# A two-block transformer layer kernel: the transposes back of the rotated q and k rows stand two units behind their unit instead of one

**Profiler page.** The page is one execution under the profiler, slowest core; times in us unless marked ns, Lnnn a source line. Parts: engine busy times, 40 slices in busy tenths (PEclk is TensorE's granted clock), DMA queues, the critical chain, the costliest instruction groups (busy, mean ns, idle before and its releaser), DMA issues. The chain is left out here.

```text
span 2316.5 us, 29448 instructions
## 1 busy us (share of the span) xinstructions
PE 2130.0 (92%) x10799; PEld 1786.8 (77%) x10799; DVE 1226.4 (53%) x1815; ACT 864.5 (37%) x1562; POOL 905.0 (39%) x624
## 2 busy tenths in 40 slices
PE   6999988778997899999999978889999999999997
PEld 5788877668786688888877756768888888888886
DVE  4443504867426743434389897678995245201232
ACT  4333225555213434343444544237775122000112
POOL 2222331332225888888841653220000333333234
PEclk9999999879999999999999998999999999999999
DMA  4111311011212122222264534200000111111131
GB/s 155 37 46 45 82 55 24 14 46 37 84 54 91 37 55 64 73 64 73 73 234 148 186 96 164 92 28 1 1 1 28 42 55 37 55 46 46 55 119 73
DMA packets 181823, 157.43 MB, mean 68 GB/s; under 512 B 27588, under 2 KB 147120, under 8 KB 181552
## 3 DMA queue, kind: packets, MB, share of 16 engines
q1 hardware_dynamic: 163904, 119.05, 17.4%
q10 hardware_dynamic: 17776, 36.51, 4.3%
HBM read 134.03 MB, written 21.50 MB: 67 GB/s over the span
## 5 line engine op out<-in xcount | busy, mean ns | idle before, releaser
L1108 POOL TENSOR_SCALAR w_hi<-w_raw 128x1024 fp32r<-128x1024 f32 x91 | 105.7, 1162 | 949.3 <-issue 902.0
L1227 PE MATMUL gemm<-h_hi,w_hi 128*128 128x512 f32 x1072 | 423.6, 395 | 8.5 <-POOL h_lo L1137 4.6
L1229 PE MATMUL gemm<-h_hi,w_lo 128*128 128x512 f32 x1072 | 419.1, 391 | 0.0
L1228 PE MATMUL gemm<-h_lo,w_hi 128*128 128x512 f32 x1072 | 419.0, 391 | 0.0
L1227 PEld LDWEIGHTS gemm<-h_hi,w_hi 128*128 128x128 f32 x1072 | 202.6, 189 | 53.1 <-issue 8.1
L1229 PEld LDWEIGHTS gemm<-h_hi,w_lo 128*128 128x128 f32 x1072 | 202.3, 189 | 42.9
L1228 PEld LDWEIGHTS gemm<-h_lo,w_hi 128*128 128x128 f32 x1072 | 202.6, 189 | 40.6
L1111 POOL TENSOR_TENSOR w_lo<-w_raw,w_hi 128x1024 fp32r<-128x1024 f32 x91 | 229.3, 2520 | 7.6
L862 POOL TENSOR_TENSOR w_lo<-wsum,w_hi 128x512 fp32r<-128x512 f32 x122 | 165.4, 1356 | 78.8 <-ACT w_hi L1679 73.6
L1679 ACT ACTIVATE w_hi<-wsum 128x512 fp32r<-128x512 f32 x155 | 98.1, 633 | 141.5 <-PE gemm L1307 62.0
L1305 PE MATMUL gemm<-h_hi,w_hi 128*128 128x512 f32 x320 | 124.5, 389 | 0.0
(11 more groups left out here) (435 smaller groups left out, 4670.2 us busy)
## 6 DMA issues: line engine op xcount, KB each, us to landing
w_raw<-in_ffn_w_down SPq DMA_DIRECT2D x132, 256.0 KB, 3.2
w_raw<-in_w_in SPq DMA_DIRECT2D x60, 512.0 KB, 3.8
w_raw<-in_ffn_w_gate SPq DMA_DIRECT2D x22, 512.0 KB, 4.1
w_raw<-in_ffn_w_up SPq DMA_DIRECT2D x22, 512.0 KB, 4.3
w_raw<-in_w_out SPq DMA_DIRECT2D x16, 512.0 KB, 3.8
xin<-in_x SPq DMA_DIRECT2D x8, 512.0 KB, 5.9
x<-in_x ACTq DMA_DIRECT2D x1, 4096.0 KB, 16.2
x_spill<-x ACTq DMA_DIRECT2D x2, 2048.0 KB, 6.6
```

Source lines behind the costliest of these rows:

```text
L1108: gp.tensor_scalar(hi[:], raw[key % 4][:], 1.0, 0.0, ALU.mult, ALU.add).then_inc(pool_hi, 1)
L1227: mm(o, hi[:, k, m], act[0][:, k, t], start=k == 0, stop=False)
L1228: mm(o, hi[:, k, m], act[1][:, k, t], start=False, stop=False)
L1229: last = mm(o, lo[:, k, m], act[0][:, k, t], start=False, stop=k == kt - 1)
```

**Starting point.**

| | us |
|---|---|
| median of 3 runs | 2317.45 |
| the profiled execution's own time | 2318.32 |
| its span in the profile | 2316.5 |
| PE busy | 2130.0 (92%) |
| DVE busy | 1226.4 (53%) |
| ACT busy | 864.5 (37%) |
| POOL busy | 905.0 (39%) |

**Task.**

```python
h = rmsnorm_2(x, norm_gain)
z = jnp.einsum('bsd,de->bse', h, w_in)
q, k, v, gate_a, u_in, v_in, gate_b, g_merge = jnp.split(z, IN_SPLITS, axis=-1)
...
q = axial_rope(rmsnorm_2(q.reshape(B, S, N_Q_HEADS, HEAD_DIM), q_gain), row_ang, col_ang)
k = axial_rope(rmsnorm_2(k.reshape(B, S, N_KV_HEADS, HEAD_DIM), k_gain), row_ang, col_ang)
v = v.reshape(B, S, N_KV_HEADS, HEAD_DIM)
attn = block_attention(q, k, v) * jax.nn.silu(gate_a)
```

**Modification.** The number that goes with ("q2B", j) in the late list says how many further units pass before the item is emitted. It goes from 1 to 2.

```diff
-    run([("q2", j) for j in (4, 0, 1, 2, 3)], lambda kd: [(0, ("q2T", kd[1])), (1, ("q2B", kd[1]))])
+    run([("q2", j) for j in (4, 0, 1, 2, 3)], lambda kd: [(0, ("q2T", kd[1])), (2, ("q2B", kd[1]))])
     run([("v2", 0)], lambda kd: [(0, ("v2T", 0))])
     run([("ga", 0)])
     flush()
```

**Forecast.** The prediction took the loop through VectorE, not TensorE's matmuls, to set the pace. Its terms, -7 early, +10 over three rounds and +3 at the end, summed to +6 us: 2323.0 us, range 2315.5 to 2329.0 us.

**Effect.** The kernel now needs 0.51% more time.

The kernel after takes 2329.9 us (median of 6 runs, 2328.66 to 2331.36), the kernel before 2318.03 us in the same comparison: the ratio is 1.0051 with a 95% interval of 1.0041 to 1.0062, 11.9 us more. The profiled execution took 2331.01 us, with a span of 2329.2 us.

What follows compares the result with a forecast made beforehand.

Steps and rivals of the forecast that it cites:

- the sum: Whole changed stretch: -7 us early, +10 us over three rounds, +3 us at the end, giving +6 us.
- this loop: Rounds: rpd's write waits for the unit and B, some 2.3 us; TensorE then waits for T's bank, at least 2.3 + 1.4 us.
- The bare exchange: Each round: 1.54 us of waiting goes, some 2.3 us ahead of rpd comes; 17.3 us against 16.5, 0.8 us more.
- w_lo under the write of rpd: Each round: rpd's write falls into GpSimd's w_lo and slows, counted at 1.6 us a round.
- The clock: Each round: TensorE's longer single stop may cost its clock, about 1 us a round more.
- The end: Before the first scores: low parts 2.88, v 1.4, fold 0.9 us and a slow last rpd, less work behind; net 3 us.
- The early gain: Start of the stretch: k's and first q's rotations follow each other, TensorE runs on without a stop; about 7 us gained.
- The way to the other side: Rounds: rpd and w_lo don't collide and the clock holds, so the early gain outweighs the rounds; about 2314.5 us.

**Why the prediction was right in its direction and wrong in its size.**

The forecast was 2323.0 us (2315.5 to 2329.0), slower; the kernel took 2329.9 us against 2318.03 before. The stretch from the first token copy to the first scores grew by 12.35 us, where the sum gave 6. A round here is the time from one of VectorE's token copies to the next; a unit is 48 matmuls of a projection; rpd is the buffer of the rotated rows.

**The main cause: one buffer for the rotated rows.** With the transposes back two units behind, VectorE may write rpd only when TensorE has done a whole further unit and then the transposes of what rpd holds; and TensorE's next q2T, the transposes that turn a unit token-major, waits for a side bank that VectorE frees only behind that write. VectorE waited 4.71, 4.30 and 4.13 us ahead of the three late writes, where the kernel before waited 1.54 us a round. With a second buffer, and the two-unit distance kept, those waits were gone, the three rounds took 17.31, 14.96 and 14.96 us, and the kernel took 2315.47 us against 2318.02 before. The second buffer with the old distance changed nothing (2319.56 against 2318.84 us). The prediction named this loop, and that step held. What it sized too small is what the long stop does to TensorE's clock, and the end.

**The bare exchange: right.** The prediction took out the 1.54 us that VectorE had waited for fresh transposes, put 2.3 us of waiting ahead of the write in, and got a round 0.8 us longer. With the clock held up by extra matmuls and GpSimd's w_lo, the low part of a weight split, moved out of the way, the wait was 2.31 to 2.34 us and the round 17.25 us, 0.8 over the 16.46 before. TensorE's stop ahead of q2T was put at 3.7 us or more (2.3 for the write and 1.4 for low parts). It was 3.27 us where w_lo alone was held back, as the bank comes free after one low part of 0.7 us, and 4.91 us in the change, where the write was 1.64 us slower.

**w_lo under the write of rpd: right.** It was put at 1.6 us a round, from one slow write before the change; the write took 3.93 us instead of 2.29 in three rounds. With w_lo held back until the write was done, all three took 2.29 us. The Trainium skill, page "SBUF — State Buffer", section "Who interferes with whom", says that a VectorE instruction with two SBUF inputs contends with a GpSimd instruction that reads SBUF, and that the one that comes second waits. The traces agree in both directions: rpd behind a w_lo was slow, the low parts, which read one input from PSUM, ran beside w_lo at their usual 2.88 us, and w_hi, the high part of the split, took 2.62 us instead of 1.05 when it began under rpd in the kernel before.

**The clock: mis-sized, the first failed step.** "About 1 us a round more" was too little. After its stop, 8.66 us the first time and 4.91 us after that, q2T ran at the lower level, 1.2 GHz (granted clock 0.50 from 1520.7 to 1522.8 us), and took 1.94 us instead of 1.29, and the unit behind it took 12.5, 12.1 and 11.9 us to the transposes back instead of 10.9; both lie on the loop. A round's excess over 16.46 us was 4.81, 4.39 and, counted to the low parts of v, 4.23 us; less 0.8 and 1.64 that leaves 2.4, 2.0 and 1.8 us for the clock, some 6 us where 3 were forecast. Filling the stops with matmuls brought the round's granted clock from 0.82 to 1.00, the round from 21.27 to 18.92 us and the stretch down by 5.96 us. The Trainium skill, page "TensorE: Matmul & The Clock Gate", section "Why this matters for your kernels", names gaps of TensorE between bursts of matmuls as what lowers the clock; the traces agree, with stops of 1.92 us before leaving the granted clock at 1.00.

**The end: mis-sized, the second failed step.** The net was put at 3 us; it was 5.25. The second set of q low parts (2.88 us), v's low parts (1.42) and the fold (0.86) come ahead of the first scores, 5.2 us. I set against them that v and the fold no longer stand behind, which bought nothing: VectorE idled 2.39 us there for the scores, and its first reduction of them began 2.1 us after the first scores before and after the change alike. The 3 us also held the slow last write, which is already one of the three slow writes of the rounds; without it the forecast for the end was 1.4 us, so the end was missed by 3.9 us and the double count hid 1.6 of them.

**The early gain: nearly right.** 7 us were forecast at the first copy of the rounds; 6.33 us came. Two collisions with w_lo lie here that were not foreseen: the multiplication of the rotation table (rope) by the gains took 2.57 us instead of 1.22, and a multiplication of the first q round took 3.25 us. With that round's w_lo held back the latter took 1.22 us and the early gain was 8.3 us.

Put together: -6.3 early, +13.4 in three rounds (forecast +10), +5.3 at the end (forecast +3), in all +12.4 us.

**The way to the other side** was that neither collision nor clock loss came, at 2314.5 us. The run with both taken away took 2317.66 us against 2318.84 before: the bare order with one buffer is about level, not 3 us faster. Its stretch adds up as 8.3 us gained early, 2.4 lost in the rounds and 5.3 at the end, 0.7 us less than before in all.

**What to carry to other kernels.**

A consumer may be put further behind its producer only as far as there are buffers: count them first. If the distance exceeds them, the producer waits for work that the list has put in between, here for a whole unit of 11 us and the transposes back, of which other work covered all but 2.3 us at full clock. When a wait moves, look at what runs at its new place: here the write fell under another engine's weight split, and two short stops of TensorE became one long one that cost its clock. At the end of a pipelined run, each item further behind is drained ahead of the next stage, so add its full length there.

**What the runs showed of the hardware that was not expected.**

A stop of 3.27 us was already enough to lower the clock in two of the three late rounds with GpSimd's w_lo held back: the eight transposes of q2T after it took 1.94 us twice and 1.30 us once. Stops of 1.92 us before the change and of about 1 us with two buffers never did. TensorE with w_lo held back:

```profile
1515.22 1.94 PE L1319 MATMUL side<-con,st2q 128*128 128x128 f32 x8 [3.27 <-DVE qp L2063]
...
1534.87 1.94 PE L1319 MATMUL side<-con,st2q 128*128 128x128 f32 x8 [3.28 <-DVE qp L2063]
...
1553.27 1.30 PE L1319 MATMUL side<-con,st2q 128*128 128x128 f32 x8 [3.27 <-DVE qp L2063]
```

And a write of rpd that began under w_lo was longer by a little less than what was left of w_lo: by 1.64 us where 1.78 us were left, in the change, and by 2.02 us where 2.16 us were left, in the kernel before.
